# Gate and up weights of every expert loaded in two halves, with a wait for each half

### Which function is being tuned?

```python
def hier_moe(x, norm_g, router_g, router_g_b, router_e, router_e_b, exp_w1, exp_w3, exp_w2):
    xt = rms_norm(x, norm_g).reshape(n * t, D_MODEL)
    ...                                  # top-1 group, top-2 experts in it -> comb (tokens, group, expert)
    out = jnp.zeros_like(xt)
    for g in range(N_GROUPS):
        h1 = jnp.einsum('td,edf->tef', xt, exp_w1[g])      # gate: 1024 -> 256 per expert
        h3 = jnp.einsum('td,edf->tef', xt, exp_w3[g])      # up:   1024 -> 256
        act = jax.nn.silu(h1) * h3 * comb[:, g, :, None]
        out = out + jnp.einsum('tef,efd->td', act, exp_w2[g])  # down: 256 -> 1024
    return x + out.reshape(n, t, D_MODEL)
```

### What does the change do?

The two-half scheme of round 0 and the loop is applied to all loads of gate and up weights: the first halves of a round's coming experts are issued when `half_ready` reaches that round, the second at `hid_ready`. `load_gate_up`, which the first seven experts use, now issues the two halves one behind the other. Each ring slot has one semaphore per half, and TensorE always waits for the first halves before k = 0 and for the second before k = 4. The down weights are loaded as before.

```diff
--- before.py
+++ after.py
@@ -456,8 +456,7 @@
         xe_zero = sem("xe_zero")
         out_stored = sem("out_stored")
 
-        w13_in = [sem(f"w13_in{i}") for i in range(RING)]
-        w13_rest = [sem(f"w13_rest{i}") for i in range(4)]
+        w13_in = [[sem(f"w13_in{i}_{h}") for i in range(RING)] for h in range(2)]
         w2_in = [sem(f"w2_in{i}") for i in range(RING)]
         gi_made = sem("gi_made")
         si_made = sem("si_made")
@@ -603,20 +602,18 @@
                 sp.wait_ge(s, value)
                 sp.sem_inc(sp_waits, 1)
 
-            def load_gate_up(s, e):
-
-                dst = w13[s][:].rearrange("p w k f -> p w (k f)")
-                for n, src in enumerate((w1, w3)):
-                    sp.dma_start(dst[:, n:n + 1, :], src[bass.ds(e, 1)].rearrange("o p f -> p o f")).then_inc(w13_in[s], 16)
-
             def load_half(s, e, h):
 
                 dst = w13[s][:].rearrange("p w k f -> p w (k f)")
                 c = slice(h * HALF, h * HALF + HALF)
-                landed_of = (w13_in, w13_rest)[h]
                 for n, src in enumerate((w1, w3)):
                     sp.dma_start(dst[:, n:n + 1, c],
-                                 src[bass.ds(e, 1)].rearrange("o p f -> p o f")[:, :, c]).then_inc(landed_of[s], 16)
+                                 src[bass.ds(e, 1)].rearrange("o p f -> p o f")[:, :, c]).then_inc(w13_in[h][s], 16)
+
+            def load_gate_up(s, e):
+
+                for h in range(2):
+                    load_half(s, e, h)
 
             def load_down(s, e):
 
@@ -658,15 +655,10 @@
                 coming = [p + RING for p in places if p + RING < FIXED]
                 if coming:
                     which = [expert_at(p) for p in coming]
-                    if q == 0:
-                        for h, free in enumerate((half_ready, hid_ready)):
-                            sp.wait_ge(free, 1)
-                            for p, e in zip(coming, which):
-                                load_half(p % RING, e, h)
-                    else:
-                        sp.wait_ge(hid_ready, q + 1)
+                    for h, free in enumerate((half_ready, hid_ready)):
+                        sp.wait_ge(free, q + 1)
                         for p, e in zip(coming, which):
-                            load_gate_up(p % RING, e)
+                            load_half(p % RING, e, h)
                     sp.wait_ge(y_done, q + 1)
                     for p, e in zip(coming, which):
                         load_down(p % RING, e)
@@ -2126,15 +2118,12 @@
                 pe.wait_ge(xv_ready, q + 1)
                 if old:
                     pe.wait_ge(gated_ready, q - 1)
-                for s, count, _ in loads:
-                    pe.wait_ge(w13_in[s], count * 32)
                 cap = P // len(loads)
                 for k in range(KT_D):
-                    if k == KT_D // 2:
-                        for s, _, rest in loads:
-                            if not (isinstance(rest, int) and rest == 0):
-                                pe.wait_ge(w13_rest[s], rest * 32)
-                    for n, (s, _, _) in enumerate(loads):
+                    if k % (KT_D // 2) == 0:
+                        for s, count in loads:
+                            pe.wait_ge(w13_in[2 * k // KT_D][s], count * 32)
+                    for n, (s, _) in enumerate(loads):
                         half = slice(n * cap, (n + 1) * cap)
                         last = pe.matmul(mm[0][half, j, :], xeT[j][:, k, half], w13[s][:, :, k, :], start=k == 0,
                                          stop=k == KT_D - 1)
@@ -2158,21 +2147,20 @@
                 if old:
                     pe.wait_ge(ya_ready, q)
                     pe.wait_ge(yv_ready, q)
-                for s, count, _ in loads:
+                for s, count in loads:
                     pe.wait_ge(w2_in[s], count * 16)
                 cap = P // len(loads)
                 for b in range(2):
                     c = slice(512 * b, 512 * b + 512)
                     for k in range(2):
-                        for n, (s, _, _) in enumerate(loads):
+                        for n, (s, _) in enumerate(loads):
                             half = slice(n * cap, (n + 1) * cap)
                             last = pe.matmul(mm[1][half, b, :], aT[:, k, half], w2s[s][:, k, c], start=k == 0, stop=k == 1)
                 last.then_inc(y_done, 1)
 
             def slots_of(q):
 
-                in_halves = [p + RING for p in ROUNDS[0]]
-                return [(p % RING, p // RING + 1, int(p in in_halves)) for p in ROUNDS[q]]
+                return [(p % RING, p // RING + 1) for p in ROUNDS[q]]
 
             pe.wait_ge(tv_used, len(TV_ORDER))
             pe.wait_ge(ta_used, len(TA_ORDER))
@@ -2185,12 +2173,12 @@
             pe.wait_ge(pass_ready, 1)
             loops_n = pe.value_load(more[0:1, 0:1], min_val=1, max_val=MORE_ITEMS // 4)
             with pe.Fori(0, loops_n) as it:
-                slots = [(0, it + 5, it + 2), (1, it + 5, it + 2)]
+                slots = [(0, it + 5), (1, it + 5)]
                 hidden(it * 2 + PAIRS, 0, slots)
                 gathered_columns(it * 2 + (PAIRS + 1), 1, it + (PAIRS // 2 + 1))
                 act_columns(it * 2 + PAIRS)
                 down(it * 2 + PAIRS, slots)
-                slots = [(2, it + 5, it + 1), (3, it + 5, it + 1)]
+                slots = [(2, it + 5), (3, it + 5)]
                 hidden(it * 2 + (PAIRS + 1), 1, slots)
                 act_columns(it * 2 + (PAIRS + 1))
                 down(it * 2 + (PAIRS + 1), slots)
```

### Where does the old version spend its time?

One profiled execution on the slowest core, in us unless ns is written; L12 is line 12 of the kernel. 1 busy time (PEld: TensorE's weight loads), 2 busy tenths in 40 slices (PEclk: granted clock), 3 DMA queues, 4 the chain that ended last, 5 costly groups with the idle time before them and its releaser, 6 DMA issues.

```text
span 711.7 us, 11540 instructions
## 1 busy us (share of the span) xinstructions
PE 615.3 (86%) x4673; PEld 451.0 (63%) x4673; DVE 319.2 (45%) x629; ACT 201.3 (28%) x343; POOL 78.8 (11%) x129
## 2 busy tenths in 40 slices
PE   4999999989899999999889995899999898299710
PEld 3999998579899999995768873333433334034200
DVE  4748978958553345678513146112112111011148
ACT  5511323243643343345003140212112111011122
POOL 0000000420001220000202211021111211101100
PEclk9899999999999999999989995799999999799975
DMA  9932230322556314578996565899999999999863
GB/s 287 278 105 104 73 106 2 121 80 85 175 158 186 119 65 155 188 271 294 332 348 249 233 251 236 322 414 419 419 420 419 420 422 419 420 395 394 314 250 134
DMA packets 76652, 179.38 MB, mean 252 GB/s; under 512 B 9358, under 2 KB 56138, under 8 KB 64808
## 3 DMA queue, kind: packets, MB, share of 16 engines
q1 hardware_dynamic: 67628, 163.47, 61.9%
q0 software_dynamic: 5600, 12.76, 4.8%
q10 hardware_dynamic: 3372, 2.42, 1.0%
HBM read 172.80 MB, written 15.61 MB: 265 GB/s over the span
## 4 chain that ended last, share of the span: by engine, by line
PE 67%; DMA 11%; SPq 8%; DVE 7%; issue 3%; ACT 2%; ACTq 1%; DVEq 0%; POOLq 0%
PE ps L1692 12%; PE ps L1694 12%; PE ps L1693 12%; PE ps L2139 10%; DMA w<-exp_w 7%; PE ps L2169 5%; SPq L618 4%; PE ps L1841 3%; PE ps L1688 3%; SPq L623 2%; PE ps L1922 2%; DMA raw<-cache_mem_k 2%; PE ps L2022 1%; DMA xs_rows<-x_sample 1%; PE ps L1859 1%
## 5 line engine op out<-in xcount | busy, mean ns | idle before, releaser
L1692 PE MATMUL ps<-xH,w_h 128*128 128x260 f32 x480 | 139.2, 290 | 0.4 <-DVE xL L1350 0.2
L2139 PE MATMUL ps<-w,xeT 128*64 128x512 f32 (+2 forms) x512 | 119.2, 634 | 20.8 <-DMA w<-exp_w 19.5
L1693 PE MATMUL ps<-xH,w_l 128*128 128x260 f32 x480 | 136.4, 284 | 0.0
L1694 PE MATMUL ps<-xL,w_h 128*128 128x260 f32 x480 | 136.3, 284 | 0.0
L2139 PEld LDWEIGHTS ps<-w,xeT 128*64 128x64 f32 (+2 forms) x512 | 41.1, 144 | 97.1 <-issue 95.3
L1692 PEld LDWEIGHTS ps<-xH,w_h 128*128 128x128 f32 x480 | 91.3, 190 | 5.6 <-issue 4.9
L1693 PEld LDWEIGHTS ps<-xH,w_l 128*128 128x128 f32 x480 | 91.2, 190 | 0.2
L1694 PEld LDWEIGHTS ps<-xL,w_h 128*128 128x128 f32 x480 | 91.3, 190 | 0.0
L1042 DVE TENSOR_TENSOR w_l<-raw,w_h 128x2048 fp32r<-128x2048 f32 x28 | 64.1, 2289 | 35.4 <-ACT w_h L739 35.4
L2169 PE MATMUL ps<-w,aT 128*64 128x512 f32 (+2 forms) x256 | 58.6, 599 | 9.3 <-DVE aT L1605 9.3
L739 ACT ACTIVATE w_h<-raw 128x2048 fp32r<-128x2048 f32 x28 | 53.4, 1906 | 25.8 <-PE ps L1694 16.2
(11 more groups left out here) (364 smaller groups left out, 922.1 us busy)
## 6 DMA issues: line engine op xcount, KB each, us to landing
w<-exp_w SPq DMA_DIRECT2D x84, 1024.0 KB, 20.6
w<-exp_w SPq DMA_DIRECT2D x24, 512.0 KB, 11.3
raw<-w_in SPq DMA_DIRECT2D x8, 1024.0 KB, 11.1
raw<-cache_mem_k SPq DMA_DIRECT2D x8, 1024.0 KB, 7.0
raw<-cache_mem_v SPq DMA_DIRECT2D x8, 1024.0 KB, 12.6
raw<-xa_wk SPq DMA_DIRECT2D x4, 1024.0 KB, 5.8
raw<-xa_wv SPq DMA_DIRECT2D x4, 1024.0 KB, 5.6
raw<-xa_wq SPq DMA_DIRECT2D x4, 1024.0 KB, 5.2
```

The lines of the kernel that those rows point to most:

```text
L1692: pe.matmul(out, h1, h2, start=start, stop=False)
L1693: pe.matmul(out, l1, h2, start=False, stop=False)
L1694: return pe.matmul(out, h1, l2, start=False, stop=stop)
L2139: last = pe.matmul(mm[0][half, j, :], xeT[j][:, k, half], w13[s][:, :, k, :], start=k == 0, stop=k == KT_D - 1)
```

### How fast was the old version?

| | |
|---|---|
| median of three runs | 713.57 us |
| profiled execution | 713.57 us, span 711.7 us |
| TensorE matmuls busy | 615.3 us (86%) |
| VectorE, ScalarE, GpSimd busy | 319.2, 201.3, 78.8 us |
| DMA moved | 179.38 MB, mean 252 GB/s |
| gate/up matmuls (L2139) | 119.2 us in 512, 19.5 us idle before them for expert weights |
| down matmuls (L2169) | 58.6 us in 256 |
| rounds of the experts | from 447.5 us; last gate/up matmul starts at 672.2 us |

### What was expected?

Expert-weight DMA was taken to set the pace from about 460 to 669 us. Slower pieces adding 8 to 11 us, perhaps 1 us for early experts and little back gave 722 us, 8 times in 10 between 715.5 and 727.

### Faster or slower?

The kernel now needs 0.58% more time.

The changed kernel takes 715.73 us (median of 10 runs, 711.76 to 717.09), the kernel before 711.56 us (10 runs in alternation with it, 709.8 to 715.31). The ratio is 1.0058, with a 95% interval from 1.0038 to 1.0080: 4.2 us slower.

The account below looks back on a forecast made before the run.

Parts of the forecast that it names:

- DMA sets the pace, so an earlier start brings nothing.: Expert stage, about 460 to 669 us: DMA queue never empty, so merely starting a load earlier cannot help.
- The four-expert round waits 31 us for weights, and the chain ends with a wait of 19.67 us.: Expert rounds: 31 us wait before 8.8 us of compute; chain end: 19.67 us wait, then 3.67 us of gate/up matmuls.
- The lower rates at both ends of the stage are the price of the smaller pieces.: Round 0 and closing loop, already halved: 404 and 391 GB/s against 421 mid-stage, blamed on 4 KB pieces.
- the rival that blamed gathers and scatters: Dips come from gathers, scatters and closing row loads, not pieces; about 709 us; faster by over 0.5% given 0.06.
- The rate of the dips, 391 to 399 GB/s, is what every round gets: Fixed rounds, 19 experts, 59.8 MB: 150 to 153 us instead of 142 at 421 GB/s, adding 8 to 11 us.
- The seven early experts cost perhaps 1 us.: First seven experts' loads are split too, mostly where engines have room: perhaps 1 us.
- The last round is halved already, so nothing changes there.: Last round: matmuls on first halves can begin sooner elsewhere, but this round is halved already; little comes back.
- The strongest way to the other side: If pieces don't cause dips, four-expert round hides half its 8.8 us, frees buffers 4 us sooner: about 709 us; faster by over 0.5%: 0.06.

### Why the direction was right and the size twice too large

The main cause of the 4.2 us is the size of the pieces. The expert stage is bound by DMA: all 16 engines are full from 460 us to the last weights, and with 4 KB instead of 8 KB per partition they move 408 instead of 414 GB/s from 470 to 668 us. That is 2.9 us. It was isolated: with every whole load only cut in two, issued at the old points and with the old waits, the rate was 407 and 409 GB/s in two profiles, and the kernel took 0.6 us longer in one set of runs and 2.8 us in another; cut in four it took 5.0 us longer at 390 GB/s. A further 1.7 us is lost in the last round, where 16 gate/up matmuls take 5.35 us at a lowered clock instead of 3.65. The sum of 4.6 us, of single profiles, stands against medians of 4.2 and, in a second set of runs, 4.3 us.

The forecast was 8.4 us (722 against 713.57), twice what was measured.

**"DMA sets the pace, so an earlier start brings nothing."** Right. TensorE waited 5.2 us less for gate and up weights, 14.3 instead of 19.5, but it then waited 6.2 us for down weights, and the time rose.

**"The four-expert round waits 31 us for weights, and the chain ends with a wait of 19.67 us."** A misreading that does not enter the sum. These are the times of two loads from issue to landing. TensorE itself stood idle for 2.47 us before that round and for 2.10 us before the last matmuls.

**"The lower rates at both ends of the stage are the price of the smaller pieces."** The kernel before moved 404 GB/s from 460 to 480 us and 399 and 391 from 620 to 660 us, against 421 in the middle. Half right. With no halves anywhere the last two stretches ran at 421 and 415 GB/s, so these dips do come with the halves, and the rival that blamed gathers and scatters is out. With whole loads cut in two at their old points of issue, and nothing else changed, the middle fell from about 420 to 413, so the pieces cost rate outside the dips too.

**"The rate of the dips, 391 to 399 GB/s, is what every round gets": this step failed.** It put 8 to 11 us on the path. Measured in the middle was 412 to 414 with the same mix of pieces, and 408 over the whole stretch, which is 2.9 us. The term was about three times too large. A dip at the end of a stage was read as the steady price of its loads. The packets tell the steady price: two of 4 KB take 325 ns where one of 8 KB takes 314, 3%, on two thirds of the bytes, so 2%. Dips remain in the changed kernel, to 380 GB/s from 600 to 620 us, around the time when the 16 halves for a four-expert round were issued (581.9 to 608.1 us), but they are short. Why the same packets are slower there (169 against 162 ns) stays open.

A rule of the Trainium skill has the same direction (DMA: Bandwidth & Descriptors, "Why small descriptors are slow"): each packet pays about 3 cycles beside one cycle per 32 bytes. By that, an estimate, 4 KB pieces would cost 1.2% and not 3% over 8 KB ones; here the measurement decides.

**"The seven early experts cost perhaps 1 us."** No sign of it. The first gate/up matmul starts at 447.40 and 443.82 us in two profiles of the changed kernel, at 447.51 before: the stages ahead of it differ by more than that from one execution to the next.

**"The last round is halved already, so nothing changes there."** Missed, in the other direction. In both profiles of the changed kernel TensorE stood idle for 2.73 and 2.48 us before the last second halves, the clock fell, and the 16 matmuls took 5.35 us. In the profile before and in both of the kernel with only the smaller pieces it had stood idle for 2.10 us or less and they took 3.65 us. The medians point the same way without proving it: in one set of runs the changed kernel took 717.07 us and the smaller pieces alone 715.59, a difference that noise could make. That the longer wait is what lowered the clock was read from traces and not isolated by a run, and it isn't the length of the wait alone: with loads cut in four a wait of 2.51 us was followed by 32 matmuls at the full clock (7.09 us). The Trainium skill (TensorE: Matmul & The Clock Gate, "HAM oscillation") describes waits for DMA between groups of matmuls, longer than these, after which each group starts at the lower clock. These traces agree that it happens, with 0.84 and 0.82 granted in the windows around the last group, and show it after shorter waits.

**The strongest way to the other side**, that a four-expert round would hide half of its 8.8 us and free its buffers 4 us sooner, had its premise right and its price wrong. The round that the prediction meant, before and in the changed kernel, each with the down matmuls of the round behind it:

```profile
567.38 8.77 PE L2139 MATMUL ps<-w,xeT 128*32 128x512 f32 x64 [2.47 <-DMA w<-exp_w]
591.18 3.70 PE L2169 MATMUL ps<-w,aT 128*128 128x512 f32 x8 [0.52 <-DVE aT L1605]
```

```profile
564.55 7.27 PE L2128 MATMUL ps<-w,xeT 128*32 128x512 f32 x64
590.79 5.37 PE L2158 MATMUL ps<-w,aT 128*128 128x512 f32 x8 [2.31 <-DMA w<-exp_w]
```

Its gate/up matmuls ended at 571.82 instead of 576.15 us, so the buffers were free 4.3 us sooner. One round later nothing was left of it: the down matmuls had to wait 2.31 us for their weights, ran at the lowered clock and ended at 596.16 instead of 594.88 us. At the second four-expert round it was the same. In the other profile its second half took 5.76 us, where all of it had taken 8.86 before, but then TensorE waited 2.62 us for the down weights and needed 5.34 us for 32 matmuls that took 3.64 before.

What isn't closed: the smaller pieces alone measured a ratio of 1.0009 (0.9987 to 1.0032) in one set and 1.0036 (1.0009 to 1.0063) in another, 0.6 and 2.8 us, where their rate of 407 to 409 GB/s asks for 2.4 to 3.4. The last 70 MB of weights took 190.5 and 189.8 us in their profiles, 190.0 in both of the changed kernel and 187.2 before, which is the cost up to the last landing without the stages ahead. Those stages scatter enough to cover the gap (the expert stage begins between 443.8 and 447.5 us in seven profiles), but no run shows that they do. Nor did a run separate the size of a piece from the number of loads, as both changed together; that single packets take 3% longer per byte on two thirds of the bytes is enough for the fall in rate from 420 to 413 GB/s, 1.7%, without a price per load.

### What carries over to other kernels?

Where the DMA queue is full, cutting loads finer so that compute can start earlier is paid in rate (here 3% per packet for 4 KB and 11% for 2 KB per partition against 8 KB). Here it returned something where no further load stood behind: without any halves, in the last round above all, the kernel took 718.29 us against 714.34, while halves in all rounds cost 4 us. A wait that becomes shorter at one place can come back at the next if the queue sets the pace. Read the price of a smaller piece from single packets or from a long steady stretch, not from the ends of a stage. And cut a load by its bytes per partition, not by its partitions.

### What was not expected of the hardware?

- A load of 512 KB into 64 partitions with 8 KB each is far slower than one into 128 partitions with 4 KB each: 256 against 414 GB/s from 540 to 560 us, with all 16 engines busy in both, and 485 ns per 8 KB packet from 480 to 540 us instead of 314. It cost 127.5 us.
- After a short idle time TensorE can lose clock as well. In the eight traces of these kernels, groups of matmuls in the expert stage that had waited up to 2.17 us for weights ran at the full clock, and those that had waited 2.62 us or more began at the lower one. In between both happened: lowered after 2.31, 2.47 and 2.48 us, not after 2.51. In the last round it was the difference between 3.65 and 5.35 us.
- With pieces of half the size a load lands sooner, after 14.8 us (512 KB) instead of 20.6 (1,024 KB), and the stage still ends later: the time to landing did not tell how fast the queue drained.
